# First modulation of a flow block in four quarters, woven into the first gated products

## The diff under test

In layer 0, each modulation product takes 256 columns of the shift and the matching 256 of the scale, so that a quarter serves two of the eight chunks. The four gated banks are held open together, and each takes two chunks per quarter; the next quarter's product and transposes stand between them. The normed tokens are copied from their banks unmodulated and modulated in place. x and ctx are loaded by SyncE ahead of the weights, and the first part of `w_in` comes in two halves between the quarters. The rows of `w_in` are dealt to partitions in blocks of 128. Biases and gains of both layers come as rows and are turned by one transpose; four products of ones follow it, ahead of the norm's transposes. Layer 1's first modulation is computed by quarters too, at its old places.

```diff
@@ psum_jobs
+        quarters = [[(("mod", q), "A"), (("modT", q), "D")] for q in range(4)]
+        jobs += [(("bg",), "D")] + [(("warm",), "")] + norms + quarters[0] + gated * opened
+        jobs += quarters[1] + quarters[2] + quarters[3] + gated * (not opened)
@@ stream, stream_slots
+        keys = [(0, "mod", 0)] + keys[0:1] + [(0, "mod", n) for n in (1, 2, 3)] + keys[1:]
+    slots = [3, 0, 2, 1, 3, 1, 2, 3, 0] if l == 0 else [0, 1, 2, 3, 0]
@@ build
-        win = [t_in["w_in"][l].rearrange("(p k) n -> p k n", k=KT) for l in range(DEPTH)]
+        win = [t_in["w_in"][l].rearrange("(k p) n -> p k n", k=KT) for l in range(DEPTH)]
@@ SyncE
+            sp.dma_start(X[:, 0:XT_TILES, :], t_in["x"][0].rearrange("(t p) d -> p t d", p=P)).then_inc(s_in[0], 16)
+            sp.dma_start(X[:, XT_TILES:, :], t_in["ctx"][0].rearrange("(t p) d -> p t d", p=P)).then_inc(s_in[1], 16)
...
+                    if key[1] == "mod" and n < 4:
+                        src = wmod[key[0]][:, :, 0:2 * D].rearrange("p k (i q c) -> p k i q c", i=2, q=4)[:, :, :, n, :]
+                        dst = dst.rearrange("p k (i c) -> p k i c", i=2)
...
+                    if key == (0, "mod", 1):
+                        dst, src = first_win
+                        sp.dma_start(dst[:, 4:, :], src[:, 4:, :]).then_inc(s_win0, 16)
@@ ScalarE
+            def quarter_rows(l, q, name):
+                half = slice(512 * (q % 2), 512 * (q % 2 + 1))
+                done(copy(msb[:, half], take(act, l, name, q)), "A", l, name, q)
...
-                for n in range(0 if l else 4):
-                    mod_rows(l, n)
-                act.wait_ge(s_modv, 2 * l + 1)
-                modulate(l, 0, TILES)
+                if l == 0:
+                    for k in range(0, KT, 2):
+                        done(copy(aT[:, k, :], take(act, 0, "norm", 0, k)), "A", 0, "norm", 0, k)
+                    for q in range(4):
+                        quarter_rows(0, q, "mod")
+                        got(act, "A", 0, "norm", 0, 2 * q)
+                        act.wait_ge(s_quarter, q + 1)
+                        for v in range(2):
+                            part = aT[:, 2 * q, 256 * v:256 * v + 256]
+                            ins = copy(part, part, ACT.Identity, bias=modv[:, 0, 0, v, 2 * q:2 * q + 1],
+                                       scale=modv[:, 0, 1, v, 2 * q:2 * q + 1])
+                        ins.then_inc(s_even, 1)
@@ TensorE
+            pe.wait_ge(s_cst, 16)
+            pe.wait_ge(s_bg, 64)
+            bank = open_(0, "bg")
+            tr(bank[:, 0:3 * KT * DEPTH], bg_rows, ident[0:3 * KT * DEPTH, 0:3 * KT * DEPTH]).then_inc(made, 1)
+            pe.wait_ge(s_setup, 4)
+            bank = open_(0, "warm")
+            for _ in range(4):
+                ins = mm(bank[:, :], zT[:, 0:P], zT[:, :], start=True, stop=True)
+            ins.then_inc(made, 1)
...
-                for i in range(0 if l else 2):
-                    mod_product(l, 2 * i)
-                    mod_product(l, 2 * i + 1)
...
-                    mod_T(l, i)
+                def quarter_T(q):
+                    got(pe, "A", 0, "mod", q)
+                    bank = open_(0, "modT", q)
+                    for j in range(4):
+                        a = 512 * (q % 2) + j * P
+                        ins = tr(bank[:, j * P:(j + 1) * P], msb[:, a:a + P], ident)
+                    ins.then_inc(made, 1)
                 norm_T(l, 0, TILES)
+                if l == 0:
+                    mod_product(0, 0)
+                    quarter_T(0)
...
-                for m in range(2):
-                    channels(w, 2 + m, "cgate", m)
-                    ins = channels(w, m, "ca", m)
+                    gated = [(2, ("cgate", 0)), (0, ("ca", 0)), (3, ("cgate", 1)), (1, ("ca", 1))]
...
+                    for q in range(4):
+                        if q == 2:
+                            pe.wait_ge(s_win0, 16)
+                        for i, (a, key) in enumerate(gated):
...
+                            for k in (2 * q, 2 * q + 1):
+                                pe.wait_ge(s_odd if k % 2 else s_even, q + 1)
+                                ins = mm(PS[jobs.where[(0,) + key]][:, :], w[:, k, a * P:(a + 1) * P], aT[:, k, :],
+                                         start=k == 0, stop=k == KT - 1, skip_group_check=True)
+                            if q == 3:
+                                ins.then_inc(made, 1)
+                            elif i == 1:
+                                mod_product(0, q + 1)
+                            elif i == 2:
+                                quarter_T(q + 1)
@@ VectorE
+            def quarter(l, q, at, *key):
+                half = mt[:, :, 4 * (q % 2):4 * (q % 2) + 4]
+                rows = take(dve, at, *key)[:, :].rearrange("p (j g c) -> p c j g", j=4, g=4)[:, 0:2, :, :]
+                done(dve.tensor_reduce(half, rows, AX_X, ALU.add), "D", at, *key)
+                got(dve, "D", at, *key)
+                ks = slice(2 * q, 2 * q + 2)
+                link(tt(modv[:, 0, :, :, ks], half.rearrange("p v (i k) -> p i v k", i=2),
+                        bc(first_bg[:, l, 0:2, ks], 2, 2), ALU.add))
+                stt(modv[:, 0, 1, :, ks], modv[:, 0, 1, :, ks], 1.0, bc(first_bg[:, l, 2, ks], 1, 2), ALU.add,
+                    ALU.mult).then_inc(s_quarter, 1)
...
+                    for k in range(1, KT, 2):
+                        done(dve.tensor_copy(aT[:, k, :], take(dve, 0, "norm", 0, k)), "D", 0, "norm", 0, k)
+                    for q in range(4):
+                        quarter(0, q, 0, "modT", q)
...
```

More of the change, by code:

```diff
@@ L185, in psum_jobs @@
     jobs = []
+    norms = [(("norm", 0, k), "AD"[k % 2]) for k in range(KT)]
+    gated = [(("cgate", 0), "A"), (("ca", 0), "D"), (("cgate", 1), "A"), (("ca", 1), "D")]
     if l == 0:
[L187 to L190, removed]
+        quarters = [[(("mod", q), "A"), (("modT", q), "D")] for q in range(4)]
+        jobs += [(("bg",), "D")] + [(("warm",), "")] + norms + quarters[0] + gated * opened
+        jobs += quarters[1] + quarters[2] + quarters[3] + gated * (not opened)
+    else:
+        jobs += norms + gated
+    jobs += [(("vec",), "D")]
     jobs += [(("scb", 0), "A"), (("scb", 1), "A"), (("scc", 0), "A"), (("scc", 1), "A")]
@@ L260, in stream @@
 def stream(l):
-    keys = [(l, "mod", n) for n in range(4)] if l == 0 else []
-    keys += [(l, "win", n) for n in (0, 1, 2, 4, 3)] + [(l, "mod", 4), (l, "mod", 5)]
+    keys = [(l, "win", n) for n in (0, 1, 2, 4, 3)] + [(l, "mod", 4), (l, "mod", 5)]
+    if l == 0:
+        keys = [(0, "mod", 0)] + keys[0:1] + [(0, "mod", n) for n in (1, 2, 3)] + keys[1:]
     keys += [(l, "wout", 0)] * (l == 0) + [(l, "mod", 6), (l, "mod", 7)] + [(l, "wout", 0)] * (l > 0)
@@ L271, in stream_slots @@
 def stream_slots(l):
-    slots = [0, 1, 2, 3] if l == 0 else []
-    slots += [0, 1, 2, 3, 0] + ([1, 2, 3, 1, 2, 1, 2] if l == 0 else [1, 2, 1, 3, 2, 1, 3])
+    slots = [3, 0, 2, 1, 3, 1, 2, 3, 0] if l == 0 else [0, 1, 2, 3, 0]
+    slots += ([1, 2, 3, 1, 2, 1, 2] if l == 0 else [1, 2, 1, 3, 2, 1, 3])
     return slots + ([1, 0, 2] + [0, 2, 0, 2] if l + 1 < DEPTH else [1, 0, 3])
@@ L314, in build @@
         rbias = sb("rbias", [P, 1])
-        gnorm = sb("gnorm", [P, 2, KT])
+        gnorm = sb("gnorm", [P, KT])
         bmod = sb("bmod", [P, 6, KT])
-        bnext = sb("bnext", [P, 2, KT])
-        gnext = sb("gnext", [P, KT])
+        first_bg = sb("first_bias_gain", [P, DEPTH, 3, KT])
         modv = sb("modv", [P, 2, 2, 2, KT])
@@ L357, in build @@
         aT = actT[:, :].rearrange("p (k t) -> p k t", k=KT)
+        bg_rows = actT[0:3 * KT * DEPTH, 0:P]
         xn = work[:, 0:4096].rearrange("p (t d) -> p t d", t=TILES)
@@ L427, in build @@
         s_inv = sem("window_counts_loaded")
-        s_in = sem("inputs_loaded")
+        s_in = [sem("x_loaded"), sem("ctx_loaded")]
         s_mpar = sem("modulation_params_loaded")
         s_par = [sem(f"params_loaded{l}") for l in range(DEPTH)]
-        s_next = sem("next_modulation_params_loaded")
+        s_bg = sem("first_bias_gain_rows_loaded")
+        s_quarter = sem("quarter_of_first_modulation_ready")
+        s_even, s_odd = sem("even_chunks_modulated"), sem("odd_chunks_modulated")
+        s_win0 = sem("second_half_of_first_weights_loaded")
         s_gs = sem("gate_rows_stored")
@@ L548, in state_in, with route @@
             return S[:, d, ORDER[d][n - 1], :] if n else S0
-        def route(dve, link, tt, ts, stt, shift_scale, first_tokens, l, nt):
+        def route(dve, link, tt, ts, stt, quarter, first_tokens, l, nt):
             N = nt * P
@@ L645, in route @@
             if l + 1 < DEPTH:
-                shift_scale(l, 1, "nextT")
+                for h in range(2):
+                    quarter(l + 1, 2 + h, l, "nextT", 1, h)
             first_tokens()
@@ L702, in load_modulation @@
             eng.dma_start(bmod[:, :, :], b).then_inc(s_mpar, 16)
-            for i in range(2):
```

(147 more changed lines are left out.)

## What the kernel has to compute

```python
m = silu(cvec) @ w_mod[l] + b_mod[l]            # cvec is c for x, c_ctx for ctx; 6 x 1024 values
sh1, sc1, ga1, sh2, sc2, ga2 = m.reshape(6, 1024)
h = rms_norm(x, g_norm1[l]) * (1 + sc1) + sh1   # the same for ctx with its own m
cols = split_columns(h @ w_in[l])               # gated linear attention | Conformer conv | short conv | pooling
a, gate = split(conf_in)                        # the "gated" products: a * sigmoid(gate)
...
x = x + ga1 * (concat(branches) @ w_out[l])
x = x + ga2 * hier_moe(rms_norm(x, g_norm2[l]) * (1 + sc2) + sh2)   # 32 experts, top 2
```

## Baseline

| | us |
|---|---|
| time, median of 3 runs | 1440.52 (1435.69 to 1440.69) |
| profiled execution | 1438.4, span 1436.6 |
| TensorE busy | 1183.7 (82%) |
| VectorE, ScalarE, GpSimd busy | 586.3, 198.9, 203.9 |
| DMA moved | 485.37 MB, 338 GB/s on average |
| granted TensorE clock, mean | 0.938 |

### Profiler output for the unedited kernel

How to read it: one execution, slowest core, us unless ns; L and a number is a source line. 1 busy time by engine, 2 the same in 40 slices (tenths; PEclk the granted TensorE clock), 3 DMA queues, 4 the chain that set the end, 5 groups by cost and what they waited for, 6 DMA issues and landing times.

```text
span 1436.6 us, 31242 instructions
## 1 busy us (share of the span) xinstructions
PE 1183.7 (82%) x12602; PEld 647.8 (45%) x12603; DVE 586.3 (41%) x1324; ACT 198.9 (14%) x422; POOL 203.9 (14%) x366
## 2 busy tenths in 40 slices
PE   3999999989989999776998799997888766667664
PEld 1545554455545555433554585544444433333332
DVE  1193144367757777544676551434111100100102
ACT  2102411340000000000000305132000000000001
POOL 4005011012111111110111011102121100100100
PEclk8899999999999999988999899998999988887878
DMA  9522484598999979999999736868999999999995
GB/s 350 197 104 73 176 299 148 204 409 324 420 417 421 419 307 417 417 423 419 418 421 418 266 127 225 304 244 349 414 418 374 421 420 417 423 419 421 421 416 235
DMA packets 99207, 485.37 MB, mean 338 GB/s; under 512 B 10247, under 2 KB 12851, under 8 KB 83170
## 3 DMA queue, kind: packets, MB, share of 16 engines
q1 hardware_dynamic: 90834, 469.96, 81.4%
q0 software_dynamic: 5712, 9.00, 1.8%
q10 hardware_dynamic: 2624, 5.89, 1.1%
HBM read 485.90 MB, written 4.23 MB: 341 GB/s over the span
## 4 chain that ended last, share of the span: by engine, by line
PE 50%; SPq 22%; DMA 15%; issue 4%; DVE 4%; ACT 3%; POOL 0%; DVEq 0%; ACTq 0%; POOLq 0%
SPq L783 20%; PE bank L1554 11%; PE bank L1268 9%; DMA ring<-in_expert_w_out 7%; PE bank L1579 6%; PE bank L1428 6%; PE bank L1569 5%; PE bank L1348 4%; PE bank L1228 2%; DMA work<-in_expert_w_out 2%; DMA ring<-in_w_mod 2%; DMA actT<-in_expert_w_in 2%; DVE resid L1675 2%; ACT msb L1004 2%; PE bank L1560 1%
## 5 line engine op out<-in xcount | busy, mean ns | idle before, releaser
L1675 DVE TENSOR_TENSOR resid<-bank,resid 128x512 f32<-128x512 f32 x384 | 238.2, 684 | 127.6 <-PE bank L1579 127.6
L1554 PE MATMUL bank<-ring,msb 128*32 128x256 f32 x3456 | 226.3, 406 | 75.2 <-DMA ring<-in_expert_w_in 55.2
L1004 ACT ACTIVATE msb<-bank 128x256 f32<-128x256 f32 (+2 forms) x190 | 69.0, 364 | 907.4 <-PE bank L1554 817.7
L1554 PEld LDWEIGHTS bank<-ring,msb 128*32 128x32 f32 x3456 | 109.0, 115 | 183.0 <-DMA ring<-in_expert_w_in 73.4
L1569 PE MATMUL bank<-ring,msb 128*32 128x256 f32 x1728 | 113.0, 405 | 39.7 <-DMA ring<-in_expert_w_out 32.1
L1919 DVE COPY msb<-bank 128x256 f32<-128x256 f32 x85 | 35.8, 421 | 269.2 <-PE bank L1518 269.1
L965 POOL COPY work<-work 128x256 f32<-128x256 f32 x86 | 34.4, 400 | 688.8 <-issue 344.4
L1268 PE MATMUL bank<-actT,ring 128*128 128x512 f32 (+1 forms) x384 | 124.9, 487 | 1.0 <-ACT actT L1043 1.0
L1579 PE MATMUL bank<-work 32*128 32x256 f32 x1376 | 111.3, 442 | 5.3 <-DVE msb L1942 4.7
L955 POOL DMA_INDIRECT work<-h_rows,gidx x86 | 88.5, 1029 | 73.9 <-POOL gidx L952 73.0
L1268 PEld LDWEIGHTS bank<-actT,ring 128*128 128x128 f32 x384 | 72.4, 190 | 51.5 <-issue 46.2
(11 more groups left out here) (255 smaller groups left out, 1067.7 us busy)
## 6 DMA issues: line engine op xcount, KB each, us to landing
ring<-in_expert_w_in SPq DMA_DIRECT2D x82, 2048.0 KB
ring<-in_expert_w_out SPq DMA_DIRECT2D x41, 2048.0 KB
ring<-in_w_mod SPq DMA_DIRECT2D x24, 2048.0 KB
actT<-in_expert_w_in SPq DMA_DIRECT2D x21, 2048.0 KB, 26.4
states<-in_expert_w_in SPq DMA_DIRECT2D x21, 2048.0 KB
work<-in_expert_w_out SPq DMA_DIRECT2D x21, 2048.0 KB
ring<-in_w_in SPq DMA_DIRECT2D x8, 2048.0 KB
ring<-in_w_out SPq DMA_DIRECT2D x4, 2048.0 KB
```

What stands on the lines that cost most here:

```text
L1004: return act.activation(o, i, func, **kw)
L1554: ins = mm(PS[1][q, 0:256], xeT[:, c % 2, BLK * (c // 2):BLK * (c // 2 + 1)], w[:, k, 256 * g:256 * (g + 1)], start=c == 0, stop=c == KT - 1)
L1675: ins = tt(v, PS[4 + g].rearrange("p (t n) -> p t n", t=2), v, ALU.add)
```

## Measured

The edit saved 0.68% of the run time.

The kernel went from 1438.75 us to 1429.16 us (medians of six runs each): the ratio is 0.9932, with a 95% interval of 0.9917 to 0.9946, so 9.6 us (7.8 to 11.9 by the interval) or 0.7% faster. The prediction was 1434 us with a range of 1427 to 1442 us.

The account below looks back on a forecast made before the run. TensorE was taken as layer 0's limit only from 45.93 us, mostly waiting before; gated products from 25.5 us, plus 27.70, 14 and 0.5 us per quarter, end near 68, about 6 us earlier; half a microsecond more off: 1434 us, range 1427 to 1442.

Parts of the forecast that it names:

- the norm start the dense stretch: Start of layer 0: with x and ctx loaded first, the norm comes about 2 us earlier, its transposes done near 18.5 us.
- The stage's lead: Layer 0's gated products were to end near 68 us instead of 73.63 us, about 6 us earlier.
- the price of the modulation products: Layer 0: three modulation products with their transposes at 4.6 us each, 14 us, added to the gated products' time.
- 25.5 + 27.70 + 14 and four waits of 0.5 us: Layer 0, TensorE: gated products' start, their own time, three modulation products with transposes, and waiting in each quarter; end near 68 us.
- the rest moves forward whole: Rest of layer 0, ahead of the expert stream: held by TensorE, not DMA, so the about 6 us should pass on undiminished.
- The ones: Start of layer 0: four added products of ones, some 3.5 us, run while TensorE would idle.
- Rows of 1 KB: Slower case: quarters with 1 KB instead of 2 KB rows load at half speed; TensorE waits every quarter, expert stream delayed.
- The price of 1452 us: Whole kernel's time, about 1452 us, if the quarters with 1 KB rows load at half the speed.
- The term for the norm's transposes without a stride: Layer 0: half a microsecond more taken off because the norm's transposes are now read without a stride.

## Afterwards

### Why the prediction was right, and which of its terms were off

**The main cause.** The change is faster because TensorE multiplies gated products while later quarters of the modulation are still loading. With the gated products put back behind all four quarters, and nothing else changed, the stage (up to the end of the gated products) ended at 77.51 instead of 61.16 us and the kernel took 1445.65 instead of 1429.16 us. These 16.5 us are more than the whole gain of 9.6 us: cut into quarters and loaded in the new order, but not woven, the start is slower than that of the kernel before. They are also more than the weaving alone is worth, since the new order of loads, which brings `w_in` ahead of the last two quarters, is of use only to a woven start. Against the quickest unwoven start that was run, the kernel before with products of ones (which nothing reads) in TensorE's idle time, the stage ends 8.8 us earlier (61.16 against 69.98 us). There the gated products waited for `w_in` up to 42.3 us, so an earlier norm alone would hardly have brought them forward (not run).

**Second, the earlier loads of x and ctx.** The prediction had the norm start the dense stretch, about 2 us earlier than before; its first square came 4.0 us earlier (8.02 instead of 12.00 us). With x and ctx back on ScalarE's queue and both awaited, the stage ended 4.50 us later and the kernel took 1434.18 us, 5.2 us less than the kernel before beside it. So without the earlier loads about half of the gain was left. How much of the 4.50 us is the norm's own was not separated: its first square came 3.06 us later, the products of ones 3.8 us later, and in both kernels the norm's transposes began only when the ones had ended (14.12 and 18.61 us).

**The stage's lead was forecast too small, by the price of the modulation products.** The prediction put the end of the gated products near 68 us, 6 us earlier than before (its terms, 25.5 + 27.70 + 14 and four waits of 0.5 us, add up to 69 us); it was 61.16 us, 12.4 us earlier. It summed three products with their transposes at 4.6 us each, taking 3.64 us per product from a row in which TensorE had just waited 3.76 us for weights. Inside the woven stretch the product takes 1.92 us and four transposes 0.60 us. That makes 2.5 instead of 4.6 us per quarter, 6 us in three quarters. The same instruction had two prices because it met two clocks: 3.64 us at a granted clock of 0.50 in the kernel before, 1.92 us at 1.00 in the woven stretch. The four small transposes behind it likewise took 1.11 us at 0.50 (with the weaving undone) or 0.60 us. The Trainium skill, "TensorE: Matmul & The Clock Gate", section "What's actually happening", says that the array's clock is set by how busy TensorE has been recently, at 1.2 or 2.4 GHz. The trace agrees here, with 1.92 us at the end of dense work and 3.64 us behind waits of 3.2 to 4 us for weights. The rest of the miss: the gated products began at 23.04 instead of 25.5 us, mostly because the first modulation product was priced at 3.64 us too; they waited for 0.24 us and not for 2 us; and they took some 30.3 us themselves instead of 27.70 us (38.12 us of the stretch, less 7.6 us of products and transposes and the 0.24 us), the first eight 5.37 us at a granted clock of 0.68, where a later eight took 3.67 us.

**That the rest moves forward whole was right among the changed kernels, and only in part against the kernel before.** The prediction let the lead pass to the end undiminished. Over four versions of the changed kernel, whose stages end 17 us apart, what lay behind the stage took 1364.1 to 1367.2 us in the profiled executions: there the lead passed one for one, within some 3 us. Against the kernel before, 9.6 us of 12.4 us of lead arrived (7.8 to 11.9 us by the interval, so the loss is only just clear of the noise). In the two profiled executions two groups account for it. Two products with a matrix of ones, at 1.98 us before, took 3.24 us after, at a granted clock of 0.59 instead of 1.00, and with the products behind them the lead fell from 12.4 to 10.7 us. The router's product took 5.34 instead of 3.70 us, at 0.68 instead of 1.00, and the lead behind it was 9.1 us; at the end of the span it was 9.7 us. These falls of the clock do not come with the weaving as such: with x and ctx loaded late the two groups took 1.98 and 3.70 us, and that kernel's lead of 7.9 us stood whole behind the router. Why the clock fell there in one kernel and not in another stays open.

The kernel before with products of ones in its idle time also lost its lead: 3.6 us at the stage, 2.1 us behind the router's product (5.22 us there), and none at the end of the span. From the group behind the router to the end, the six profiled executions took 1141.4 to 1146.1 us. That is within what executions of one kernel differ by, so where its last 2 us went is not shown. Nor is the new way of layer 1's modulation shown to cost anything: 1141.4 us of this stretch belong to the changed kernel, 1142.0 us to the kernel before.

So the errors of the prediction had opposite signs: 6 us more lead than forecast, 3 us less of it passed on. That the time fell inside the range is in part luck: with the whole lead it would have been near 1426 us (1438.75 - 12.4, an estimate), just below it.

**The ones were rightly given no gain, but they are not free either.** The prediction let four products of ones run in idle time at 3.5 us. They took 6.05 us, 0.76 us for each of the eight matmuls in the profile where the gated products before took 0.43 us at a granted clock of 1.00. That this was the low clock is inferred from the length alone: the trace holds no record of the clock before 13.0 us. They also held the norm's transposes back. With one tiny product in their place the stage ended 0.64 us earlier, at 60.52 us, and the kernel took 1428.40 us, no different within its interval. The transposes of the norm served as well: the modulation product behind them took 1.92 us in both. And in the kernel before, where nothing was woven, seven products of ones in the idle time made the stage 3.6 us shorter and the time no shorter (1439.41 against 1439.35 us).

**Rows of 1 KB did not hurt, as forecast.** The way to a slower kernel was that quarters with rows of 1 KB load at half the speed. In the woven stretch TensorE waited for no weight, and in 20 to 40 us the DMA moved 346 GB/s, against 375 before. The Trainium skill, "DMA: Bandwidth & Descriptors", section "Specifications", asks for at least 512 bytes in a transfer to run at line rate. The trace agrees that 1 KB rows are far from halving the rate, though the loads of the two windows are not the same, and the 8% between them may be partly the rows. The price of 1452 us for this way was given without its working, and no run tests it.

**The term for the norm's transposes without a stride was too big.** Half a microsecond was taken off for it, without a row; at a granted clock of 1.00 the 32 transposes took 3.73 us with the stride (in the kernel before with products of ones) and 3.66 us without.

### What to carry to other kernels

When a contraction waits for all of a factor that comes from memory in pieces, hold its output banks open and do each piece's share as it lands; cutting and reordering the loads without interleaving the work was a loss here (1445.65 against 1439.35 us). Price an operation by a row of the state it will run in, not by a row behind a wait: here the same product cost 3.64 or 1.92 us. Filler that is to raise the clock was worth nothing here, where real work was about to follow. A few microseconds won early should be counted at the end of the run and not at the end of the stage.

### What the runs showed of the hardware that was not expected

The clock falls at different groups from one kernel to the next, though the instructions and the waits around them are the same. Two products of 512 columns with a matrix of ones (four matmuls in the profile) took 1.98 us in the kernel before, in that kernel with products of ones in its idle time, and in the changed kernel with x and ctx loaded late or with the weaving undone, with no fall of the granted clock. They took 3.24 us in the changed kernel and 3.53 us in the changed kernel without its products of ones, at a granted clock of 0.59 and 0.54. All six follow the same idle time of 1.23 us and the same small products. The router's product took 3.70 us in three of these kernels and 5.2 to 5.3 us in the other three. Each is one trace of one execution. So a difference of 1 or 2 us between two kernels, at one place, can be such a fall, with no difference in the instructions there.
